# All eight gate/up row tiles of each expert in split form, in four pieces

## The chip, the cores and the metric

The kernel runs on one core of one Trainium2 chip. The metric is the device time of one execution in microseconds (us). Before the change the median of three runs is 520.29 us (519.58 to 520.34).

## What is computed

One layer of an encoder on 512 tokens of width 1024, all in float32. The front half (a combined projection, a pooling mixer, chunked attention, an S5 state space mixer, an output projection and a LayerNorm) is not touched by the change. The back half routes each token to two of 16 experts:

```python
def moe(h, combine, w_gate, w_up, w_down):
    out = jnp.zeros_like(h)
    for e in range(N_EXPERTS):
        a = jax.nn.silu(h @ w_gate[e]) * (h @ w_up[e])
        out = out + combine[..., e:e + 1].astype(h.dtype) * (a @ w_down[e])
    return out
```

`w_gate[e]` and `w_up[e]` are 1024 x 256, `w_down[e]` is 256 x 1024. The result of the layer is LayerNorm(ALPHA * h + moe + a gated embedding term). The kernel computes an expert only for the tokens that were routed to it: up to 128 of them in a slot tile of their own, with some spare tiles for experts that have more.

## The kernel before

**The expert loop.** Each of the 16 experts is one round. Its weights (3 MB) are loaded by SP into one of four buffers `ebuf`; its 128 tokens are gathered by POOL into `hg` (region_e). Then:

- TensorE (PE) turns the tokens, eight 128 x 128 transposes into the two banks `B_TOK` (`turn_tokens`, L1056).
- ScalarE (ACT) copies them out of the banks (`hgT_copy`, L717 to L719).
- PE multiplies them with gate and up together, 512 columns wide, in eight row tiles of 128 rows each (KD = 8), into one bank (`gate_up_split`, L1072 to L1085).
- ACT takes the silu (L732), VectorE (DVE) multiplies it by up (`gate_times_up`, L1516), PE turns the product (`turn_act`, L1090), and PE multiplies it with down (`down_split`, L1098).
- ACT copies the result out (`y_copy`, L751) and POOL scatters it to memory.

**Split form.** A float32 operand is cut into an upper part, a copy rounded to the type fp32r, and a lower part, the rest. A product then is three fp32r products: upper times upper, lower tokens times upper weights, upper tokens times lower weights. ACT makes the upper parts: `x_hi` of the tokens (`tokens_upper`, L718 and L719), `gu_hi` of gate and up (`gate_up_upper`, L726, in pieces of two row tiles), `act_hi` (L741), `dn_hi` of down (`down_upper`, L743). DVE makes the lower parts by a subtraction: `x_lo` (`tokens_lower`, L1522 and L1523), `gu_lo` (`gate_up_lower`, L1530, again a piece for two row tiles, written in place of the weights), `act_lo` (L1535) and `dn_lo` (`down_lower`, L1537). Before the change KS = 6: six of the eight row tiles are in split form, three pieces; the first two row tiles stay float32 products of float32 tokens (`hgT`, L717, and L1072). There is one `gu_hi`, one `x_lo` and one `dn_hi` for all experts, two `x_hi`.

**The order of each engine**, written out by hand (no planner), for expert e:

- PE: gate/up of e; transposes of the tokens of e + 1; down of e - 1, which waits for `act_lo` and `dn_lo` of e - 1 ahead of its first product; transposes of the product of e.
- ACT: silu of e; copies of the tokens of e + 1; `gu_hi` of e + 1, piece by piece; `act_hi` and `dn_hi` of e; `y_copy` of e - 1.
- DVE: product of e; `x_lo` of e + 1; `gu_lo` of e + 1, piece by piece; `act_lo` and `dn_lo` of e.

In the first round there is no down product. In the last one no transposes of tokens stand between gate/up and the down product of expert 14. The down product of expert 15 comes behind, in float32 (L1106).

Of the kernel before, what the change touches and what calls it, by code (L numbers as in the profile page):

```python
# [19 lines left out]
ALU = mybir.AluOpType  # L20
ACT = mybir.ActivationFunctionType
AX = mybir.AxisListType

P = 128
# [3 lines left out]
KD = D // P  # L28
# [12 lines left out]
EPS = 1e-5  # L41
NEG = -1.0e30
BIG = 3.0e38
KS = 6
CAP = P
OVER = 7
SLOT_TILES = NE + OVER
# [37 lines left out]
B_TOK, B_GU, B_ACT, B_DN = (4, 5), (3, 6), (7, 0), (1, 2)  # L85
# [6 lines left out]
def trunk(nc, io, out):  # L92
    with ExitStack() as ctx:
# [7 lines left out]
        start = -(-nc.sbuf_base // 32) * 32  # L101
# [70 lines left out]
        hgT = RG[:, 0:2048].rearrange("p (r k s) -> p r k s", r=2, k=KD)  # L172
# [17 lines left out]
        ebuf = [RA[:, 0:6144], RA[:, 6144:12288], RB[:, 0:6144], RC[:, 0:6144]]  # L190
# [8 lines left out]
        def over(name, cols, at):  # L199
            return nc.alloc_sbuf_tensor_at(name, [P, cols], F32R, offset=at)  # L200
# [3 lines left out]
        dn_lo = [over(f"down_lower{b}", 2 * D, E0[b] + 4 * 4096) for b in range(4)]  # L204
        gu_hi = over("gate_up_upper", KS * 2 * DE, H0)
        x_hi = [over(f"tokens_upper{r}", KS * P, G0 + 4 * (1024 * r + (KD - KS) * P)) for r in range(2)]
        x_lo = over("tokens_lower", KS * P, H0 + 4 * 4096)
        act_hi = [over(f"act_upper{r}", DE, C0 + 4 * (6144 + 768 * r + 512)) for r in range(2)]
        act_lo = [over(f"act_lower{r}", DE, C0 + 4 * (7680 + DE * r)) for r in range(2)]

        bank = [ctx.enter_context(nc.psum_tensor(f"bank{i}", [P, 512], F32)) for i in range(8)]
# [338 lines left out]
        def _(ac):  # L550
            a = nc.scalar
            n = [0]
# [161 lines left out]
            def hgT_copy(e, r):  # L714

                ac.wait_ge(S["pe_hgT"], e + 1)
                a.activation(hgT[:, r, 0:2, :], bank[B_TOK[0]][:, 0:2 * P].rearrange("p (k s) -> p k s", k=2), ACT.Copy)  # L717
                a.activation(x_hi[r][:, 0:2 * P], bank[B_TOK[0]][:, 2 * P:4 * P], ACT.Copy).then_inc(S["hgT_evac"], 1)  # L718
                a.activation(x_hi[r][:, 2 * P:6 * P], bank[B_TOK[1]][:], ACT.Copy).then_inc(S["hgT_evac"], 1)  # L719

            def gate_up_upper(b, loads):

                ac.wait_ge(S[f"e_in{b}"], 48 * loads)
                for c in range(KS // 2):
                    at = (KD - KS + 2 * c) * DE
                    a.activation(gu_hi[:].rearrange("p (u n) -> p u n", u=2)[:, :, 2 * c * DE:2 * (c + 1) * DE],  # L726
                                 ebuf[b][:, 0:4096].rearrange("p (u n) -> p u n", u=2)[:, :, at:at + 2 * DE], ACT.Copy).then_inc(S["gu_hi_set"], 1)

            def expert(e, b, loads, last=False):
                r = b % 2  # L730
                ac.wait_ge(S["pe_gu"], e + 1)
                a.activation(act_e[:, r, 0, :], bank[B_GU[r]][:, 0:DE], ACT.Silu).then_inc(S["silu_done"], 1)  # L732
                if not last:
                    hgT_copy(e + 1, 1 - r)
                    gate_up_upper((b + 1) % 4, loads if b < 3 else loads + 1)
                ac.wait_ge(S["pe_aT"], e + 1)
                if last:

                    a.activation(act_e[:, r, 2, :], bank[B_ACT[r]][:, 0:DE], ACT.Copy).then_inc(S["aT_hi"], 1)
                    return  # L740
                a.activation(act_hi[r][:], bank[B_ACT[r]][:, 0:DE], ACT.Copy).then_inc(S["aT_hi"], 1)  # L741
                ac.wait_ge(S[f"e_in{b}"], 48 * loads)
                a.activation(dn_hi[:], ebuf[b][:, 4096:6144], ACT.Copy).then_inc(S["dn_hi_set"], 1)  # L743
# [8 lines left out]

            ac.wait_ge(S["pe_pg"], 2 * NT)
            hgT_copy(0, 0)
            ac.wait_ge(S["ple_done"], 2 * NT)
            gate_up_upper(0, 1)
# [38 lines left out]
        def _(pe):  # L795
            mm = nc.tensor.matmul
# [268 lines left out]
            def gate_up_split(e, b, r):  # L1065

                out_ = bank[B_GU[r]][:].rearrange("p (u n) -> p u n", u=2)
                w = ebuf[b][:, 0:4096].rearrange("p (u k n) -> p k u n", u=2, k=KD)
                w_hi = gu_hi[:].rearrange("p (u k n) -> p k u n", u=2, k=KS)
                w_lo = gu_lo[b][:].rearrange("p (u k n) -> p k u n", u=2, k=KD)  # L1070
                for k in range(KD - KS):
                    mm(out_, hgT[:, r, k, :], w[:, k], start=(k == 0), stop=False)  # L1072
                C = KS // 2
                for c in range(C):
                    pe.wait_ge(S["gu_hi_set"], C * e + c + 1)
                    for k in (2 * c, 2 * c + 1):
                        mm(out_, x_hi[r][:, k * P:(k + 1) * P], w_hi[:, k], start=False, stop=False)  # L1077
                    if c == 0:
                        pe.wait_ge(S["gu_lo_set"], (C + 1) * e + 1)
                    for k in (2 * c, 2 * c + 1):  # L1080
                        mm(out_, x_lo[:, k * P:(k + 1) * P], w_hi[:, k], start=False, stop=False)  # L1081
                for c in range(C):
                    pe.wait_ge(S["gu_lo_set"], (C + 1) * e + c + 2)
                    for k in (2 * c, 2 * c + 1):
                        last = mm(out_, x_hi[r][:, k * P:(k + 1) * P], w_lo[:, KD - KS + k], start=False, stop=(k == KS - 1))  # L1085
                return last
# [80 lines left out]
        def _(dv):  # L1167
            v = nc.vector
            tt, ts, stt = v.tensor_tensor, v.tensor_scalar, v.scalar_tensor_tensor
            n = [0]  # L1170
# [67 lines left out]
            for lo, hi, by in ((2, 3, 1), (3, 5, 2), (5, 9, 4)):  # L1238
                w = hi - lo
# [56 lines left out]
            for k in range(6):  # L1296
                dv.wait_ge(S["pe_bxT"], k + 1)
                r, q = k // 3, 4 * (k % 3)
# [219 lines left out]
            def gate_up_lower(e, b):  # L1518

                dv.wait_ge(S["hgT_evac"], 2 * e + 2)  # L1520
                r = b % 2
                tt(x_lo[:, 0:2 * P], bank[B_TOK[0]][:, 2 * P:4 * P], x_hi[r][:, 0:2 * P], ALU.subtract)  # L1522
                tt(x_lo[:, 2 * P:6 * P], bank[B_TOK[1]][:], x_hi[r][:, 2 * P:6 * P], ALU.subtract).then_inc(S["gu_lo_set"], 1)  # L1523
                w = ebuf[b][:, 0:4096].rearrange("p (u n) -> p u n", u=2)
                w_lo = gu_lo[b][:].rearrange("p (u n) -> p u n", u=2)
                w_hi = gu_hi[:].rearrange("p (u n) -> p u n", u=2)
                for c in range(KS // 2):
                    dv.wait_ge(S["gu_hi_set"], KS // 2 * e + c + 1)
                    at = (KD - KS + 2 * c) * DE
                    tt(w_lo[:, :, at:at + 2 * DE], w[:, :, at:at + 2 * DE], w_hi[:, :, 2 * c * DE:2 * (c + 1) * DE], ALU.subtract).then_inc(S["gu_lo_set"], 1)  # L1530
# [8 lines left out]
            def step(e, b, last=False):  # L1539

                gate_times_up(e, b % 2)
                if not last:
                    gate_up_lower(e + 1, (b + 1) % 4)
                    lower_parts(e, b)

            gate_up_lower(0, 0)
            for e in range(4):
                step(e, e)
# [109 lines left out]
```

## Time and profile before

| | us |
|---|---|
| median of three runs | 520.29 |
| the profiled execution | 521.26 |
| its span, first to last instruction | 519.5 |
| silu of expert 0 starts (L732) | 328.75 |
| silu of expert 2 starts | 347.25 |
| silu of expert 15 starts | 473.51 |
| PE's last matmul starts, about | 481 |

The profile is one execution taken by the hardware profiler. PE is TensorE's matmuls and PEld its weight loads, which run beside them. In a timeline each row has the start, the duration, engine, line, operation, output<-input, and how many instructions follow each other in it (x3); a row of several spans from the first start to the last end. Instructions of one engine overlap a little, so the distance from one start to the next (the pitch) is what an instruction costs in a row, and it is shorter than its duration. A float32 matmul shows as two records, so four records of L1072 are two products. In brackets stands the idle time ahead of a row and what ended it.

### The profile page before, as it was taken

To read this page: it belongs to the slowest core of one execution; us is meant where nothing else is said; L and a number is where in the kernel's file an instruction comes from. 1 tells how busy PE (TensorE), PEld (TensorE's weight loads), DVE (VectorE), ACT (ScalarE), POOL (GpSimd) and SP (SyncE) were. 2 spreads that over 40 slices of the span, in tenths; PEclk is the share of its full clock that TensorE was granted. 3 is DMA by queue.
4 is the path that set the end of the run, shared out by engine and by line. 5 is a ranking of instruction groups with operands and counts; after the bars stand their busy time and mean duration, and the time that the engine had idled before them with its cause. 6 is when DMAs were issued, how large, how long until landed. Compare 5 with 4: busy or idle time off the path is not lost.

```text
span 519.5 us, 5052 instructions
## 1 busy us (share of the span) xinstructions
PE 468.2 (90%) x1774; PEld 278.1 (54%) x1774; DVE 317.1 (61%) x517; ACT 199.2 (38%) x336; POOL 140.9 (27%) x138
## 2 busy tenths in 40 slices
PE   6999999999989999999999998999999999998000
PEld 2444446656854454444345444777777777775000
DVE  0189996596694246676072413778778778774197
ACT  0310001405568500003000003678678678674061
POOL 5008503600396740002000640011221221211042
PEclk9999999999999999999998899999999999999755
DMA  8992001526789480012400024989999999700454
GB/s 269 379 315 40 0 0 42 64 50 202 230 316 400 178 355 40 40 42 98 185 1 1 0 46 183 353 312 365 370 358 399 362 363 393 283 39 26 146 212 162
DMA packets 37305, 98.96 MB, mean 190 GB/s; under 512 B 16961, under 2 KB 22673, under 8 KB 30865
## 3 DMA queue, kind: packets, MB, share of 16 engines
q1 hardware_dynamic: 28272, 88.50, 46.2%
q0 software_dynamic: 5088, 8.49, 4.6%
q10 hardware_dynamic: 3920, 1.66, 1.4%
q8 instruction: 13, 0.21, 0.2%
q14 instruction: 12, 0.09, 0.1%
HBM read 91.18 MB, written 14.17 MB: 203 GB/s over the span
## 4 chain that ended last, share of the span: by engine, by line
PE 86%; DVE 4%; ACT 4%; DMA 3%; issue 1%; SPq 0%; DVEq 0%; POOLq 0%; ACTq 0%
PE bank L1014 11%; PE bank L801 11%; PE bank L943 10%; PE bank L1098 8%; PE bank L1072 5%; PE bank L808 4%; PE bank L818 4%; PE bank L1077 4%; PE bank L1081 4%; PE bank L1085 4%; PE bank L831 3%; PE bank L1017 3%; PE bank L1056 3%; DVE region_f L1580 2%; PE bank L903 2%; PE bank L937 2%
## 5 line engine op out<-in xcount | busy, mean ns | idle before, releaser
L1014 PE MATMUL bank<-region_c,region_g 128*128 128x512 f32 x128 | 59.5, 620 | 0.0
L943 PE MATMUL bank<-region_b,region_e 128*128 128x512 f32 x128 | 56.3, 595 | 0.6 <-DVE region_f L1384 0.6
L801 PE MATMUL bank<-region_e,region_a 128*128 128x512 f32 x128 | 55.4, 594 | 0.0
L1014 PEld LDWEIGHTS bank<-region_c,region_g 128*128 128x128 f32 x128 | 25.1, 199 | 31.5 <-issue 31.4
L801 PEld LDWEIGHTS bank<-region_e,region_a 128*128 128x128 f32 x128 | 24.2, 190 | 30.6 <-issue 30.0
L943 PEld LDWEIGHTS bank<-region_b,region_e 128*128 128x128 f32 x128 | 23.8, 190 | 29.5 <-issue 28.1
L1077 PE MATMUL bank<-gate_up_upper,tokens_upper 128*128 128x512 f32 x96 | 36.2, 458 | 0.0
L468 POOL TENSOR_SCALAR region_b<-region_b,vec 128x1024 f32<-128x1024 f32 x8 | 23.3, 2932 | 37.8 <-DMA region_b<-in_w_out 37.8
L510 POOL DMA_INDIRECT expert_scratch<-region_g,inv_t x8 | 11.4, 1427 | 74.6 <-ACT region_g L751 74.6
L1081 PE MATMUL bank<-gate_up_upper,tokens_lower 128*128 128x512 f32 x96 | 29.8, 392 | 0.0
L698 ACT ACTIVATE region_h<-bank 128x512 f32<-128x512 f32 x8 | 4.8, 598 | 63.2 <-PE bank L1014 63.2
L1530 DVE TENSOR_TENSOR gate_up_lower<-region_a,gate_up_upper 128x1024 fp32r<-128x1024 f32 x24 | 28.0, 1221 | 0.0
L808 PE MATMUL bank<-region_e,region_a 128*128 128x512 f32 x48 | 22.9, 641 | 4.7 <-DMA region_a<-in_w_in 4.7
L1402 DVE TENSOR_TENSOR region_h<-region_h,bank 128x512 f32<-128x512 f32 x8 | 5.5, 687 | 35.4 <-PE bank L1017 30.7
L1384 DVE SCALAR_TENSOR_TENSOR region_f<-bank,rms_r,region_f 128x512 f32<-128x512 f32 x24 | 18.0, 751 | 12.6 <-PE bank L943 12.0
L1098 PE MATMUL bank<-down_upper,act_upper 128*128 128x512 f32 x60 | 24.6, 411 | 0.3 <-DVE down_lower L1537 0.3
L1085 PE MATMUL bank<-gate_up_lower,tokens_upper 128*128 128x512 f32 x96 | 24.5, 390 | 0.0
L510 POOL DMA_INDIRECT expert_scratch<-region_b,inv_t x8 | 10.5, 1310 | 50.1 <-ACT region_b L751 46.5
L726 ACT ACTIVATE gate_up_upper<-region_a 128x1024 fp32r<-128x1024 f32 x24 | 23.7, 1067 | 0.0
L1077 PEld LDWEIGHTS bank<-gate_up_upper,tokens_upper 128*128 128x128 f32 x96 | 18.1, 189 | 10.4 <-issue 4.5
L1098 PE MATMUL bank<-down_upper,act_lower 128*128 128x512 f32 x60 | 23.7, 394 | 0.0
L1098 PE MATMUL bank<-down_lower,act_upper 128*128 128x512 f32 x60 | 23.5, 391 | 0.0
(298 smaller groups left out, 937.8 us busy)
## 6 DMA issues: line engine op xcount, KB each, us to landing
region_a<-in_w_exp_gate SPq DMA_DIRECT2D x8, 1024.0 KB
region_a<-in_w_exp_up SPq DMA_DIRECT2D x8, 1024.0 KB
region_a<-in_w_exp_down SPq DMA_DIRECT2D x8, 1024.0 KB
region_a<-in_w_in SPq DMA_DIRECT2D x3, 1536.0 KB, 17.0
region_b<-in_w_out SPq DMA_DIRECT2D x1, 4096.0 KB, 13.9
region_c<-in_w_ple_gate SPq DMA_DIRECT2D x1, 4096.0 KB, 15.0
region_b<-in_w_exp_gate SPq DMA_DIRECT2D x4, 1024.0 KB
region_b<-in_w_exp_up SPq DMA_DIRECT2D x4, 1024.0 KB
```

The source lines that it names most:

```text
L468: g.tensor_scalar(w_o[:, k, :], w_o[:, k, :], vec[:, V_GAIN + k:V_GAIN + k + 1], None, ALU.mult).then_inc(S["wo_scaled"], 1)
L726: a.activation(gu_hi[:].rearrange("p (u n) -> p u n", u=2)[:, :, 2 * c * DE:2 * (c + 1) * DE], ebuf[b][:, 0:4096].rearrange("p (u n) -> p ...
L801: last = mm(bank[bank_i][:], w[:, k, m * P:(m + 1) * P], xT[:, k, :], start=(k == 0), stop=(k == KD - 1))
L808: last = mm(bank[m][:], w_ssm[:, k, m * P:(m + 1) * P], xT[:, k, :], start=(k == 0), stop=(k == KD - 1))
L943: last = mm(bank[WO_AT[half][group]][:], hdT[:, k, t * P:(t + 1) * P], w_o[:, k, half * 512:half * 512 + 512], start=(i == 0), stop=(i == ...
L1014: last = mm(bank[PG_AT[k % 2]][:], hT[:, c, t * P:(t + 1) * P], w_pg[:, c, cols], start=(c == 0), stop=(c == KD - 1))
L1072: mm(out_, hgT[:, r, k, :], w[:, k], start=(k == 0), stop=False)
L1077: mm(out_, x_hi[r][:, k * P:(k + 1) * P], w_hi[:, k], start=False, stop=False)
L1081: mm(out_, x_lo[:, k * P:(k + 1) * P], w_hi[:, k], start=False, stop=False)
L1085: last = mm(out_, x_hi[r][:, k * P:(k + 1) * P], w_lo[:, KD - KS + k], start=False, stop=(k == KS - 1))
L1098: last = mm(bank[B_DN[half]][:], x[r][:, k * P:(k + 1) * P], w[:, k * D + half * 512:k * D + half * 512 + 512], start=(i == 0), stop=(i == ...
L1530: tt(w_lo[:, :, at:at + 2 * DE], w[:, :, at:at + 2 * DE], w_hi[:, :, 2 * c * DE:2 * (c + 1) * DE], ALU.subtract).then_inc(S["gu_lo_set"], 1)
```

## The change

`KS` goes from 6 to 8. Everything that is sized by it grows: four pieces of `gu_hi` and `gu_lo` instead of three, `x_hi` and `x_lo` with eight tiles instead of six. The two float32 products of an expert are gone, and the float32 copy of two token tiles with them. ACT copies the tokens in two pieces of 512 columns instead of 256, 256 and 512; DVE subtracts them in two pieces of 512 instead of 256 and 512.

```diff
--- before.py
+++ after.py
@@ -41,7 +41,7 @@
 EPS = 1e-5
 NEG = -1.0e30
 BIG = 3.0e38
-KS = 6
+KS = 8
 CAP = P
 OVER = 7
 SLOT_TILES = NE + OVER
@@ -714,9 +714,8 @@
             def hgT_copy(e, r):
 
                 ac.wait_ge(S["pe_hgT"], e + 1)
-                a.activation(hgT[:, r, 0:2, :], bank[B_TOK[0]][:, 0:2 * P].rearrange("p (k s) -> p k s", k=2), ACT.Copy)
-                a.activation(x_hi[r][:, 0:2 * P], bank[B_TOK[0]][:, 2 * P:4 * P], ACT.Copy).then_inc(S["hgT_evac"], 1)
-                a.activation(x_hi[r][:, 2 * P:6 * P], bank[B_TOK[1]][:], ACT.Copy).then_inc(S["hgT_evac"], 1)
+                for u in range(2):
+                    a.activation(x_hi[r][:, 4 * u * P:4 * (u + 1) * P], bank[B_TOK[u]][:], ACT.Copy).then_inc(S["hgT_evac"], 1)
 
             def gate_up_upper(b, loads):
 
@@ -1065,16 +1064,13 @@
             def gate_up_split(e, b, r):
 
                 out_ = bank[B_GU[r]][:].rearrange("p (u n) -> p u n", u=2)
-                w = ebuf[b][:, 0:4096].rearrange("p (u k n) -> p k u n", u=2, k=KD)
                 w_hi = gu_hi[:].rearrange("p (u k n) -> p k u n", u=2, k=KS)
                 w_lo = gu_lo[b][:].rearrange("p (u k n) -> p k u n", u=2, k=KD)
-                for k in range(KD - KS):
-                    mm(out_, hgT[:, r, k, :], w[:, k], start=(k == 0), stop=False)
                 C = KS // 2
                 for c in range(C):
                     pe.wait_ge(S["gu_hi_set"], C * e + c + 1)
                     for k in (2 * c, 2 * c + 1):
-                        mm(out_, x_hi[r][:, k * P:(k + 1) * P], w_hi[:, k], start=False, stop=False)
+                        mm(out_, x_hi[r][:, k * P:(k + 1) * P], w_hi[:, k], start=(k == 0), stop=False)
                     if c == 0:
                         pe.wait_ge(S["gu_lo_set"], (C + 1) * e + 1)
                     for k in (2 * c, 2 * c + 1):
@@ -1519,8 +1515,8 @@
 
                 dv.wait_ge(S["hgT_evac"], 2 * e + 2)
                 r = b % 2
-                tt(x_lo[:, 0:2 * P], bank[B_TOK[0]][:, 2 * P:4 * P], x_hi[r][:, 0:2 * P], ALU.subtract)
-                tt(x_lo[:, 2 * P:6 * P], bank[B_TOK[1]][:], x_hi[r][:, 2 * P:6 * P], ALU.subtract).then_inc(S["gu_lo_set"], 1)
+                tt(x_lo[:, 0:4 * P], bank[B_TOK[0]][:], x_hi[r][:, 0:4 * P], ALU.subtract)
+                tt(x_lo[:, 4 * P:8 * P], bank[B_TOK[1]][:], x_hi[r][:, 4 * P:8 * P], ALU.subtract).then_inc(S["gu_lo_set"], 1)
                 w = ebuf[b][:, 0:4096].rearrange("p (u n) -> p u n", u=2)
                 w_lo = gu_lo[b][:].rearrange("p (u n) -> p u n", u=2)
                 w_hi = gu_hi[:].rearrange("p (u n) -> p u n", u=2)
```

In PE's order for expert 1 (`region_a` holds its float32 weights, `region_g` its float32 tokens) gate/up begins before the change so:

```order
L1090 MATMUL bank<-ident,region_c 128x128
L1072 MATMUL bank<-region_a,region_g 128x512 [waits a_ready,hgT_evac,e_in1]
L1072 MATMUL bank<-region_a,region_g 128x512
L1077 MATMUL bank<-gate_up_upper,tokens_upper_60 128x512 [waits gu_hi_set]
L1077 MATMUL bank<-gate_up_upper,tokens_upper_60 128x512
L1081 MATMUL bank<-gate_up_upper,tokens_lower 128x512 [waits gu_lo_set]
```

and with it so:

```order
L1086 MATMUL bank<-ident,region_c 128x128
L1073 MATMUL bank<-gate_up_upper,tokens_upper_60 128x512 [waits a_ready,gu_hi_set,hgT_evac,e_in1]
L1073 MATMUL bank<-gate_up_upper,tokens_upper_60 128x512
L1077 MATMUL bank<-gate_up_upper,tokens_lower 128x512 [waits gu_lo_set]
L1077 MATMUL bank<-gate_up_upper,tokens_lower 128x512
L1073 MATMUL bank<-gate_up_upper,tokens_upper_60 128x512 [waits gu_hi_set]
```

The first product of a round now also waits for the first piece of `gu_hi`; two float32 products ahead of it went, and six fp32r products come in further on.

DVE's order from the product of one expert to the next one, before:

```order
L1516 TENSOR_TENSOR region_c<-region_c,bank 128x256 [waits pe_aT,silu_done]
L1522 TENSOR_TENSOR tokens_lower<-bank,tokens_upper_60 128x256 [waits hgT_evac]
L1523 TENSOR_TENSOR tokens_lower<-bank,tokens_upper_60 128x512
L1530 TENSOR_TENSOR gate_up_lower_53<-region_c,gate_up_upper 128x2x512 [waits gu_hi_set] x3
L1535 TENSOR_TENSOR act_lower_64<-bank,act_upper_62 128x256 [waits aT_hi]
L1537 TENSOR_TENSOR down_lower_56<-region_b,down_upper 128x2048 [waits dn_hi_set]
```

and now:

```order
L1512 TENSOR_TENSOR region_c<-region_c,bank 128x256 [waits pe_aT,silu_done]
L1518 TENSOR_TENSOR tokens_lower<-bank,tokens_upper_60 128x512 [waits hgT_evac]
L1519 TENSOR_TENSOR tokens_lower<-bank,tokens_upper_60 128x512
L1526 TENSOR_TENSOR gate_up_lower_53<-region_c,gate_up_upper 128x2x512 [waits gu_hi_set] x4
L1531 TENSOR_TENSOR act_lower_64<-bank,act_upper_62 128x256 [waits aT_hi]
L1533 TENSOR_TENSOR down_lower_56<-region_b,down_upper 128x2048 [waits dn_hi_set]
```

The sequence is the same; one subtraction of tokens is wider and one more of weights stands ahead of the two that the down product waits for.

## Rows read from the trace of the kernel before

**Rows 1.** The page: busy time, and two costly groups (duration of one in ns).

```profile
PE 468.2 (90%) x1774; PEld 278.1 (54%) x1774; DVE 317.1 (61%) x517; ACT 199.2 (38%) x336; POOL 140.9 (27%) x138
...
L1530 DVE TENSOR_TENSOR gate_up_lower<-region_a,gate_up_upper 128x1024 fp32r<-128x1024 f32 x24 | 28.0, 1221 | 0.0
...
L726 ACT ACTIVATE gate_up_upper<-region_a 128x1024 fp32r<-128x1024 f32 x24 | 23.7, 1067 | 0.0
```

**Rows 2.** Busy time by engine, silu of expert 2 to silu of 14.

```profile
core 0: us, PE busy (x) PEld busy (x) DVE busy (x) ACT busy (x) POOL busy (x), PEclk, DMA share, GB/s
347.25:463.81 116.56, 116.56 (x530) 90.20 (x529) 89.88 (x96) 89.11 (x133) 27.89 (x23) 1.00 0.86 333
```

**Rows 3.** Timeline of ACT in one round in the middle (expert 6).

```profile
386.10 0.39 ACT L732 ACTIVATE region_c<-bank 128x256 f32<-128x256 f32 x1 [1.80 <-PE bank L1085]
386.98 0.38 ACT L717 ACTIVATE region_g<-bank 128x256 f32<-128x256 f32 x1 [0.49 <-PE bank L1056]
...
387.52 0.61 ACT L719 ACTIVATE tokens_upper<-bank 128x512 fp32r<-128x512 f32 x1
388.00 2.97 ACT L726 ACTIVATE gate_up_upper<-region_c 128x1024 fp32r<-128x1024 f32 x3
390.84 0.40 ACT L741 ACTIVATE act_upper<-bank 128x256 fp32r<-128x256 f32 x1
391.11 1.94 ACT L743 ACTIVATE down_upper<-region_b 128x2048 fp32r<-128x2048 f32 x1
392.91 1.10 ACT L751 ACTIVATE region_g<-bank 128x512 f32<-128x512 f32 x2
```

**Rows 4.** Timeline of DVE in the same round.

```profile
388.16 0.43 DVE L1522 TENSOR_TENSOR tokens_lower<-bank,tokens_upper 128x256 fp32r<-128x256 f32 x1 [1.22 <-ACT tokens_upper L719]
388.50 0.68 DVE L1523 TENSOR_TENSOR tokens_lower<-bank,tokens_upper 128x512 fp32r<-128x512 f32 x1
389.10 3.50 DVE L1530 TENSOR_TENSOR gate_up_lower<-region_c,gate_up_upper 128x1024 fp32r<-128x1024 f32 x3
392.52 0.42 DVE L1535 TENSOR_TENSOR act_lower<-bank,act_upper 128x256 fp32r<-128x256 f32 x1
393.08 2.29 DVE L1537 TENSOR_TENSOR down_lower<-region_b,down_upper 128x2048 fp32r<-128x2048 f32 x1
```

**Rows 5.** Timeline of PE and PEld in the same round.

```profile
386.69 0.48 PE L1098 MATMUL bank<-down_upper,act_upper 128*128 128x512 f32 x1
...
390.20 0.19 PEld L1072 LDWEIGHTS bank<-region_c,region_g 128*128 128x128 f32 x1 [0.24 <-issue]
...
391.06 0.19 PEld L1077 LDWEIGHTS bank<-gate_up_upper,tokens_upper 128*128 128x128 f32 x1 [0.24 <-ACT gate_up_upper L726]
...
394.02 1.32 PEld L1085 LDWEIGHTS bank<-gate_up_lower,tokens_upper 128*128 128x128 f32 x6
```

**Rows 6.** Timelines of ACT, DVE and PE in the first three rounds (experts 0 to 2).

```profile
321.33 0.39 ACT L717 ACTIVATE region_g<-bank 128x256 f32<-128x256 f32 x1 [2.06 <-PE bank L1056]
...
322.62 1.96 PE L1072 MATMUL bank<-region_a,region_g 128*128 128x512 f32 x4 [1.39 <-ACT tokens_upper L719]
...
328.75 0.39 ACT L732 ACTIVATE region_c<-bank 128x256 f32<-128x256 f32 x1 [2.13 <-PE bank L1085]
...
330.87 1.95 PE L1072 MATMUL bank<-region_a,region_g 128*128 128x512 f32 x4 [0.72 <-issue]
...
335.72 2.29 DVE L1537 TENSOR_TENSOR down_lower<-region_a,down_upper 128x2048 fp32r<-128x2048 f32 x1
...
338.16 0.47 PE L1098 MATMUL bank<-down_upper,act_upper 128*128 128x512 f32 x1 [0.33 <-DVE down_lower L1537]
...
338.47 0.39 PE L1098 MATMUL bank<-down_lower,act_upper 128*128 128x512 f32 x1
...
347.25 0.39 ACT L732 ACTIVATE region_c<-bank 128x256 f32<-128x256 f32 x1 [2.34 <-PE bank L1085]
```

**Rows 7.** Timeline of PE in the last round (expert 15).

```profile
473.31 0.40 PE L1098 MATMUL bank<-down_upper,act_upper 128*128 128x512 f32 x1
473.55 0.40 PE L1098 MATMUL bank<-down_lower,act_upper 128*128 128x512 f32 x1
```

## The prediction

> **What bounds the kernel now.** First the page's busy shares [rows 1]: PE 90% of the span, DVE 61%, ACT 38%. These are means over very different stages, and the change touches one, the expert loop. So next the busy time of that stretch [rows 2]: from the silu of expert 2 to that of 14 PE is busy for all of 116.56 us, twelve rounds of 9.713 us each, with the clock at its full 2.4 GHz. DVE is busy for 89.88 us of it (7.49 a round) and ACT for 89.11 (7.43). So PE sets the pace now, and both other engines have some 2.2 us of idle time a round. Whether these 2.2 us are there to be spent is the question, and shares can't answer it. Last the timelines of one round, to see what stands in line behind what.
>
> I count from the start of the silu of expert e, call it g(e); it marks the end of gate/up. D(e) is the start of the first down product of expert e, which PE reaches one round later, at g(e+1) + 0.59 (386.69 less 386.10) [rows 3, 5]. That is g(e) + 10.30. Ahead of D(e) DVE must have finished `down_lower` of e, and that has a long row of work in front of it, which is started by g(e) itself [rows 3, 4]. ACT begins the token copies at g + 0.88. DVE begins `tokens_lower` at g + 2.06 when the last copy has ended, `gate_up_lower` at 3.00, `act_lower` at 6.42, `down_lower` at 6.98, and ends at 9.27 (393.08 + 2.29). In the first round where PE did wait for it, PE's matmul came 0.15 us after that end (335.72 + 2.29 = 338.01, then 338.16) [rows 6]. So this chain would allow D at g + 9.42, and PE comes at 10.30: **the chain has 0.88 us to spare**, less than half of what the idle time seems to offer.
>
> **What the change does to PE.** Gone are two float32 products, four records with a pitch of 0.43 (390.20 to 391.06 is two) [rows 5]: 1.72 us. New are six fp32r products. Six of them in a row have a pitch of 0.226 ((1.32 - 0.19) / 5) [rows 5]; between pieces it is up to 0.23, so 1.37 us. PE saves 0.35 us a round, and its own round would be 9.36.
>
> **What it does to the chain.** Every added instruction is a wider or a further copy of one that the rows show.
> - ACT's token copies: before three, from 386.98 to 388.00, 1.02 us. A copy of 512 columns has a pitch of 0.48 (387.52 to 388.00), so two make 0.96. The copies end 0.06 earlier and `tokens_lower` starts at g + 2.00.
> - `tokens_lower`: before 0.34 + 0.60 (388.16, 388.50, 389.10) [rows 4], now 2 x 0.60 = 1.20. `gate_up_lower` starts at 3.20. The first `gate_up_upper` piece ends at 0.88 + 0.96 + 1.07 = 2.91, so it doesn't hold this up.
> - `gate_up_lower`: four pieces instead of three, pitch 1.14 ((3.50 - 1.22) / 2, with 1.22 from the page [rows 1]), 4.56 in all. ACT delivers a piece every 0.95 ((2.97 - 1.07) / 2), so DVE never waits. `act_lower` starts at 7.76.
> - `act_lower`: pitch 0.34, as for the other subtraction of 256 columns. Before, DVE then waited 0.22 for `down_upper` to end at 393.05. Now ACT starts `act_upper` at 4.74 - 0.06 + 0.95 = 5.63, `down_upper` at 5.90, and ends it at 7.84 [rows 3], 0.26 us ahead of DVE. So `down_lower` runs from 8.10 to 10.39, and D(e) can't be before **g(e) + 10.54**.
>
> PE would reach it at 9.36 + 0.59 = 9.95. It stands 0.59 us. Behind D(e) come the down products, the turned product and gate/up of e + 2: from 338.16 to 347.25, where PE had waited for DVE too, 9.09 us [rows 6], now 8.74. So g(e+2) = g(e) + 10.54 + 8.74 = g(e) + 19.28. **Two rounds take 19.28 us, where 19.43 were needed and PE alone would need 18.72.** The delay of g(e+2) relative to g(e+1) gives the odd experts the time that they lack, so one long round (about 9.9) and one of about 9.4 take turns.
>
> Other waits of a round: PE's 24 products of gate/up take 5.5 us and end ahead of g(e+1), so they begin no earlier than about g + 3.6 (9.36 less 5.5, and a little for the signal). The first upper piece is there at 2.91, `tokens_lower` at 3.28, and the four lower pieces by 4.4 to 7.9, while PE asks for the last one 22 products later, at about 8.6. None waits. `y_copy` now ends by about g + 8.9, ahead of the next silu. SP's loads and POOL's gathers hang on the same PE events as before and move with them.
>
> **The ends of the loop**, where no older work covers the new wait [rows 6].
> - Expert 0: PE waits for the tokens and begins at 322.62. Now it needs the first upper piece too: 321.33 + 0.96 + 1.07 + 0.15 = 323.51, 0.89 later. It saves 0.35. Each next piece comes 0.95 after the last, and PE uses one up in 0.92, so one weight load lies open, 0.08 (338.16 to 338.47 is 0.31 where 0.23 is usual). g(0) comes 0.62 us later.
> - Expert 1 has the same at g + 3.06 instead of 2.12; it ends hidden, as D(0) waits for the chain anyway. D(0) was at g(0) + 9.41 (there PE already waited, having a shorter round) and is now at + 10.54: 1.13 later.
> - D(0) to D(14) took 473.31 - 338.16 = 135.15 [rows 6, 7], and takes 7 x 19.28 = 134.96: 0.19 less. Before, this stretch had the last round's shortcut (no transposes ahead of D(14)) in it; now the chain sets D(14) and the shortcut gives nothing.
> - D(14)'s second product came 0.24 after the first (473.31, 473.55) [rows 7], behind an open load it comes 0.31 after: 0.07. What follows is unchanged.
>
> **Sum**: + 0.62 + 1.13 - 0.19 + 0.07 = + 1.6 us. The profiled execution took 521.26, 0.97 over the median, so 522.9 for it, and 520.29 + 1.6 = **521.9 us** for the median.
>
> The 1.6 is a small difference of large parts: PE alone saves 0.35 x 16 = 5.6. The Trainium skill (Perfetto Trace Analysis, section Identifying the Most-Contended Engine) has one find the engine with the highest occupancy and improve that one. By it the 5.6 us would count in full, about 514.7. The trace speaks against that, since 0.35 a round less on PE meets a chain with 0.88 to spare that grows by 1.12.
>
> **The rivals.** 0.2% of the time, 1.04 us, is about what a measurement of this kernel can tell from no change.
> - *PE still sets the pace: faster.* The chain would have to be 0.6 us shorter than I add up, for instance because the fourth piece overlaps a wait that I don't see. For it: PE is the engine that is full [rows 2]. Against: the chain's members are all in [rows 4] with one wait among them, 0.22 us, already used. Its price: g(0) + 0.62, g(1) another 0.67 (0.94 - 0.35 + 0.08), D(0)'s old wait, 0.33 of it shown and 0.58 with the weight loads, gone, 14 rounds at - 0.35: - 4.2 us, 516.1. Chance 0.08.
> - *No change to be seen.* The chain is on the path but a little shorter, by 0.07 to 0.2 us a pass. It is passed eight times (D(0), D(2) to D(14)), so 0.07 makes 0.6 us, + 1.0; 0.2 makes the sum 0. For it: pitches here are known to 0.01 and there are seven of them. Against: the same sum for the old chain gives D(0) and the idle times of DVE as they are. 520.8. Chance 0.24.
> - *ACT falls behind too: slower still.* `down_upper` ends only 0.26 ahead of DVE's need. If ACT's pieces or copies slide by more than that (the fourth piece makes DVE and ACT work beside each other for longer), all beyond it lengthens the chain: 0.3 a pass makes 2.4 us, 524.3. Against: ACT's pieces show 1067 ns in all rounds [rows 1]. Chance 0.08.
> - My forecast, 0.60, by itself from 521.3 to 522.7 (0.1 us a pass either way is 0.8).
>
> **How the numbers follow.** Faster by over 0.2%: the first rival, 0.08. Within 0.2%: the second, 0.24. Slower: the forecast and the third, 0.68. The range runs from 520.4, into the second rival, to 523.2, above the forecast's own; it leaves out the first, the third and the far end of the second, some 0.2.
>
> **What would show it.** In the changed profile: PE with idle time of about 0.6 us ahead of the first down product in every second round, released by DVE `down_lower`; silus that start 9.4 and 9.9 us apart in turn, 19.28 for two; DVE without idle time from `tokens_lower` to the end of `down_lower`, 8.4 us; the first gate/up product at about 323.5, released by `gate_up_upper`; D(0) 10.5 after the first silu. Even rounds of 9.36 with PE full would prove the first rival right; `down_lower` released by ACT the third; float32 records of gate/up in the loop would mean that the change does not do what it says, which the order already excludes.

## The result and the profile after

The changed kernel takes 523.82 us (median of four runs, 523.09 to 524.84) against 520.18 for the kernel before (four runs): a ratio of 1.0060, 95% interval 1.0034 to 1.0086, 3.6 us slower. In a later session with more runs of both it was 1.0057 (1.0040 to 1.0075). The prediction said 521.9 and at most 523.2. The direction held; the size was off by 1.9 us and the range missed the time. Of the 69 later runs of the kernel before, two took 533.75 and 1181.15 us at mean clocks of 0.919 and 0.403 and are left out of every ratio. The profiled execution took 524.84 us with a span of 523.1, 3.6 above the one of before in both.

First the loop itself. The page's busy times, to hold against [rows 1]:

```profile
PE 466.6 (89%) x1806; PEld 286.4 (55%) x1806; DVE 339.2 (65%) x533; ACT 213.3 (41%) x336; POOL 142.3 (27%) x138
```

The silus of experts 6 to 9 (ACT timeline), then DVE's row of work that the silu of expert 5 (379.61) starts, and PE's first down product of expert 5, which it reaches in round 6:

```profile
388.98 0.39 ACT L731 ACTIVATE region_c<-bank 128x256 f32<-128x256 f32 x1 [0.56 <-PE bank L1081]
...
398.87 0.38 ACT L731 ACTIVATE region_c<-bank 128x256 f32<-128x256 f32 x1 [1.10 <-PE bank L1081]
...
408.24 0.38 ACT L731 ACTIVATE region_c<-bank 128x256 f32<-128x256 f32 x1 [0.57 <-PE bank L1081]
...
418.12 0.38 ACT L731 ACTIVATE region_c<-bank 128x256 f32<-128x256 f32 x1 [1.08 <-PE bank L1081]
```

```profile
381.60 0.69 DVE L1518 TENSOR_TENSOR tokens_lower<-bank,tokens_upper 128x512 fp32r<-128x512 f32 x1 [1.16 <-ACT tokens_upper L718]
382.21 0.68 DVE L1519 TENSOR_TENSOR tokens_lower<-bank,tokens_upper 128x512 fp32r<-128x512 f32 x1
382.81 4.62 DVE L1526 TENSOR_TENSOR gate_up_lower<-region_b,gate_up_upper 128x1024 fp32r<-128x1024 f32 x4
387.35 0.42 DVE L1531 TENSOR_TENSOR act_lower<-bank,act_upper 128x256 fp32r<-128x256 f32 x1
387.68 2.28 DVE L1533 TENSOR_TENSOR down_lower<-region_a,down_upper 128x2048 fp32r<-128x2048 f32 x1
```

```profile
390.11 0.47 PE L1094 MATMUL bank<-down_upper,act_upper 128*128 128x512 f32 x1 [0.29 <-DVE down_lower L1533]
```

Two things are to be seen. The silus stand 9.89, 9.37 and 9.88 us apart: a long and a short round in turn, where all were 9.71 before [rows 2, 3]. And DVE runs from `tokens_lower` (381.60) to the end of `down_lower` (389.96) without a pause, 8.36 us; 0.15 later comes PE's first down product (390.11), which had waited for it. In the kernel before, DVE's last subtraction of [rows 4] ended at 395.37 and the product came at 396.41, 1.04 later. The 0.29 us in the bracket is less than the 0.6 forecast, as a product's duration is longer than its pitch; by starts, the product stands 1.13 us behind the silu (388.98 to 390.11), 0.54 more than the 0.59 of before.

Then the start of the loop. PE's timeline, two rounds, to hold against [rows 6], and with it D(14), to hold against [rows 7]:

```profile
323.30 0.70 PE L1073 MATMUL bank<-gate_up_upper,tokens_upper 128*128 128x512 f32 x2 [2.27 <-ACT gate_up_upper L725]
323.83 0.62 PE L1077 MATMUL bank<-gate_up_upper,tokens_lower 128*128 128x512 f32 x2
...
324.91 1.05 PE L1077 MATMUL bank<-gate_up_upper,tokens_lower 128*128 128x512 f32 x2
325.77 1.05 PE L1073 MATMUL bank<-gate_up_upper,tokens_upper 128*128 128x512 f32 x2
...
328.17 0.62 PE L1077 MATMUL bank<-gate_up_upper,tokens_lower 128*128 128x512 f32 x2
...
333.71 0.70 PE L1073 MATMUL bank<-gate_up_upper,tokens_upper 128*128 128x512 f32 x2 [1.65 <-ACT gate_up_upper L725]
...
336.34 1.05 PE L1073 MATMUL bank<-gate_up_upper,tokens_upper 128*128 128x512 f32 x2
...
341.68 0.48 PE L1094 MATMUL bank<-down_upper,act_upper 128*128 128x512 f32 x1
...
476.54 0.47 PE L1094 MATMUL bank<-down_upper,act_upper 128*128 128x512 f32 x1 [0.72 <-DVE down_lower L1533]
```

and the busy time by engine in stretches of the same time (the column PEclk is the granted clock, 1.00 is 2.4 GHz):

```profile
core 0: us, PE busy (x) PEld busy (x) DVE busy (x) ACT busy (x) POOL busy (x), PEclk, DMA share, GB/s
319.00:324.80 5.80, 3.53 (x17) 2.51 (x16) 3.93 (x6) 3.74 (x6) 0.98 (x1) 0.98 0.88 349
324.80:328.20 3.40, 3.40 (x10) 2.59 (x10) 3.27 (x3) 2.48 (x3) 0.00 (x0) 0.53 1.01 412
328.20:335.20 7.00, 5.30 (x27) 4.22 (x26) 2.97 (x5) 4.04 (x6) 0.00 (x0) 0.97 0.88 308
335.20:338.40 3.20, 3.20 (x10) 2.49 (x9) 3.20 (x3) 3.20 (x4) 0.00 (x0) 0.53 0.64 271
```

PE's idle time ahead of gate/up is 2.27 us in round 0 (1.39 before) and 1.65 in round 1 (0.72 before), released by `gate_up_upper` as forecast. But a little over 1 us after PE is busy again, pairs of products go from 0.62 to 1.05 us: the clock fell to its lower level, 1.2 GHz. Read in steps of 0.2 us, the granted clock is 0.50 from 324.55 to 327.96 and from 334.79 to 338.20, 3.4 us each time (the windows above are a little off these edges, so they show 0.53). In the kernel before it is 1.00 all through these rounds. The silu of expert 0 comes 10.67 us after the start of its token transposes (319.99 to 330.66), before it was 8.56 (320.19 to 328.75).

Where the 3.6 us came from, with the first token transpose as the start: D(14), the first down product of expert 14, was at + 153.12 (473.31 - 320.19) and is at + 156.55 (476.54 - 319.99), 3.43 later. Ahead of the loop the changed execution is 0.20 us shorter (319.99 against 320.19), and from D(14) to the end of the span it is 0.37 longer (46.56 against 46.19). Another execution of the same changed kernel (k8, below) takes 47.00 there, so I take these two for noise.

### The profile page after: what moved, and what is told of

The parts are those of the page before. It is cut to its first block, busy times and chain, and to the rows that moved or that the text cites. A ratio compares the mean times of both kernels' runs of the same rounds, so it can differ in the third digit from the quotient of the medians.

```text
span 523.1 us, 5164 instructions
## 1 busy us (share of the span) xinstructions
PE 466.6 (89%) x1806; PEld 286.4 (55%) x1806; DVE 339.2 (65%) x533; ACT 213.3 (41%) x336; POOL 142.3 (27%) x138
## 4 chain that ended last, share of the span: by engine, by line
PE 72%; DVE 17%; ACT 4%; issue 3%; DMA 3%; DVEq 0%; SPq 0%; POOLq 0%; ACTq 0%
PE bank L1013 11%; PE bank L800 11%; PE bank L942 10%; DVE gate_up_lower L1526 5%; PE bank L1094 5%; PE bank L807 5%; PE bank L817 4%; PE bank L1073 4%; PE bank L1077 3%; PE bank L1081 3%; DVE down_lower L1533 3%; PE bank L1016 3%; PE bank L830 2%; DVE region_f L1576 2%; ACT tokens_upper L718 2%
## 5 line engine op out<-in xcount | busy, mean ns | idle before, releaser
L1013 PE MATMUL bank<-region_c,region_g 128*128 128x512 f32 x128 | 57.9, 606 | 0.0
L1073 PE MATMUL bank<-gate_up_upper,tokens_upper 128*128 128x512 f32 x128 | 42.7, 416 | 3.9 <-ACT gate_up_upper L725 3.9
L1077 PE MATMUL bank<-gate_up_upper,tokens_lower 128*128 128x512 f32 x128 | 41.5, 407 | 0.0
L1526 DVE TENSOR_TENSOR gate_up_lower<-region_a,gate_up_upper 128x1024 fp32r<-128x1024 f32 x32 | 37.0, 1219 | 0.0
L510 POOL DMA_INDIRECT expert_scratch<-region_g,inv_t x8 | 13.0, 1629 | 77.1 <-ACT region_g L750 77.1
L1081 PE MATMUL bank<-gate_up_lower,tokens_upper 128*128 128x512 f32 x128 | 31.8, 390 | 0.0
L725 ACT ACTIVATE gate_up_upper<-region_a 128x1024 fp32r<-128x1024 f32 x32 | 31.2, 1060 | 0.0
L1073 PEld LDWEIGHTS bank<-gate_up_upper,tokens_upper 128*128 128x128 f32 x128 | 24.0, 198 | 8.9 <-issue 4.2
L1077 PEld LDWEIGHTS bank<-gate_up_upper,tokens_lower 128*128 128x128 f32 x128 | 25.2, 197 | 5.7
L1081 PEld LDWEIGHTS bank<-gate_up_lower,tokens_upper 128*128 128x128 f32 x128 | 24.0, 188 | 5.0
```

The lines of the kernel that those rows point to most:

```text
L510: gp.indirect_dma_start(out=ye_d, out_offset=bass.IndirectOffsetOnAxis(ap=idx, axis=0), in_=src, in_offset=None, bounds_check=2 * T - 1, o ...
L1013: last = mm(bank[PG_AT[k % 2]][:], hT[:, c, t * P:(t + 1) * P], w_pg[:, c, cols], start=(c == 0), stop=(c == KD - 1))
L1073: mm(out_, x_hi[r][:, k * P:(k + 1) * P], w_hi[:, k], start=(k == 0), stop=False)
```

## The experiments

Each ratio is to the kernel before in the same session. Below, a fall is a stretch at 1.2 GHz in the first two rounds. The profiled executions without one have mean clocks of 0.962 to 0.966, the three with falls 0.957. Of the other executions only the mean clock is known; I count those under 0.960 as having falls. That these lie in the first two rounds as well isn't shown, and the mean doesn't tell one fall from two.

| kernel | ratio (95%) | runs, of them with mean clock under 0.960 |
|---|---|---|
| changed, first session | 1.0060 (1.0034 to 1.0086) | 4, 4 |
| k8, changed again | 1.0057 (1.0040 to 1.0075) | 6, 5 |
| k8_fill | 1.0008 (0.9993 to 1.0022) | 12, 0 |
| k8_fill1 | 1.0026 (1.0006 to 1.0046) | 12, 5 |
| k6_wait | 1.0027 (1.0001 to 1.0053) | 12, 5 |
| k8_late | 0.9976 (0.9957 to 0.9996) | 12, 9 |
| k6_late | 0.9998 (0.9981 to 1.0015) | 12, 2 |
| k8_late_fill | 0.9928 (0.9912 to 0.9943) | 6, 0 |
| k8_late_fill_again | 0.9926 (0.9899 to 0.9953) | 6, 0 |
| k8_late_early_fill | 0.9951 (0.9935 to 0.9968) | 12, 0 |
| kernel before, in these three sessions | 1 | 27, 23 and 17; 0, 0 and 0 |

No edit but the last one touches what lies ahead of the loop, yet the first token transpose starts anywhere from 317.45 to 320.26 us in the profiled executions. The ratios seem to carry some of this: by its ratio k8_fill is 0.4 us over the kernel before, by its loop 1.4 (D(14) at + 154.55 from the first transpose, against + 153.12). So a ratio settles no more than about 1 us here, and sizes are best taken from the rows of the loop.

**PE kept busy in both gaps (k8_fill).**

```diff
+            def keep_busy(n):
+                for _ in range(n):
+                    mm(bank[B_DN[1]][:], ident[:], xh[:, 0, 0:512], start=True, stop=True)
...
             tokens_of(0, 1)
+            pe.wait_ge(S["ple_done"], 2 * NT - 1)
+            keep_busy(2)
...
             for e in range(4):
+                if e == 1:
+                    keep_busy(2)
                 expert(e, e, 1, first=(e == 0))
```

> The changed kernel, with PE kept busy in its two gaps at the start of the loop: two float32 products (ident times xh) into an idle bank ahead of gate/up of expert 0 and of expert 1. Theory A: of the 3.6 us that the change costs, 2.0 come from two stretches at half clock (1.2 GHz) that follow PE's longer idle times of 2.27 and 1.65 us in rounds 0 and 1. Without these gaps the granted clock stays 1.00, expert 0's silu comes 1.5 us earlier, D(0) is again 10.5 us behind it, and the time is 521.8. Rival B: the clock falls because of what PE runs there (fp32r products behind float32 ones), whatever stands in the gap: 0.53 in the same two stretches and 523.8. Both: the loop itself unchanged, two rounds in 19.3 us.

Measured: 1.0008, 0.5% less than the changed kernel and also less than the 521.8 us expected (1.003), by about the 1 us named above. PE's timeline at the start of the loop:

```profile
318.27 1.04 PE L1055 MATMUL bank<-ident,region_e 128*128 128x128 f32 x8
319.15 1.88 PE L1135 MATMUL bank<-region_f,ident 128*128 128x512 f32 x4
321.58 0.70 PE L1073 MATMUL bank<-gate_up_upper,tokens_upper 128*128 128x512 f32 x2 [0.55 <-ACT gate_up_upper L725]
...
323.05 0.62 PE L1077 MATMUL bank<-gate_up_upper,tokens_lower 128*128 128x512 f32 x2
...
337.92 0.47 PE L1094 MATMUL bank<-down_upper,act_upper 128*128 128x512 f32 x1 [0.77 <-DVE down_lower L1541]
```

All pairs of split products but the first of a round (0.70) take 0.62 to 0.64 us, the granted clock is 1.00 throughout, and the silu of expert 0 (327.42) comes 9.15 us after the start of the transposes, 1.52 earlier than in the changed kernel; D(0) is 10.50 behind it. D(14) comes 2.00 us earlier than in the changed kernel (+ 154.55 against + 156.55), as expected. None of 12 runs had a mean clock under 0.960. The filling does nothing but fill the gaps (all but 0.55 us of the one in round 0), so the falls hang on them. Rival B, that the kind of products alone brings them, is out: they are the same here.

**Only the added wait, in the kernel before (k6_wait).**

```diff
+                if isinstance(e, int) and e < 2:
+                    pe.wait_ge(S["gu_hi_set"], KS // 2 * e + 1)
                 for k in range(KD - KS):
```

> The kernel before (six split tiles, two float32 ones) with only the added wait: in rounds 0 and 1 PE also waits for the first piece of gate_up_upper before its first float32 product. Theory A: the two idle times grow by 0.9 us each, the clock falls behind them as in the changed kernel, and the time is 520.2 + 0.9 + 0.4 for the waits (the rest of round 1 is hidden by the chain that sets D(0)) and 1.7 to 3.4 for the clock: 523.2 to 524.9. Rival B (the kind of products makes the clock fall): clock 1.00, 521.5.

```profile
320.82 1.95 PE L1074 MATMUL bank<-region_a,region_g 128*128 128x512 f32 x4 [2.33 <-ACT gate_up_upper L726]
...
330.06 1.95 PE L1074 MATMUL bank<-region_a,region_g 128*128 128x512 f32 x4 [1.71 <-ACT gate_up_upper L726]
```

Measured: PE is idle for 2.33 and 1.71 us, close to the 2.27 and 1.65 of the changed kernel, and the profiled execution shows no fall (clock 1.00). The twelve runs fall into two groups: seven with a mean clock of 0.962 or 0.963, 519.67 to 521.74 us (middle 520.63), and five with 0.956 to 0.959, 523.18 to 526.28 (middle 524.3). In the same session none of 27 runs of the kernel before was under 0.960. So, as far as the mean clock tells, the wait by itself brings falls, but not in each execution. The runs with falls are where theory A put them (523.2 to 524.9), the others 0.9 us below what rival B gave (again the 1 us of the ratios: in the rows D(14) is 1.39 us later than before); the difference of 3.7 us is a little more than the 3.4 that I had allowed for two falls.

**The changed kernel again (k8).**

> The changed kernel again, in the same session as the kernel before and the variants. Theory A, as it stands after the first runs: behind idle times of 2.3 and 1.7 us the clock falls in some executions and not in others (the variant with only the added wait split into runs of mean clock 0.962 at 520.6 and of 0.956 to 0.959 at 524.3; in the one with the late wait 9 of 12 runs had 0.955 to 0.958). So here: most runs at 0.956 and about 2.8 us slower, if any, the others at 0.962 to 0.963; ratio to before 1.005 to 1.007. If the kind of products alone decided it (rival B), no run would show 0.962.

Five of six runs at 0.956 to 0.958, one at 0.962, 1.0057. That one, 522.14 us, is the profiled one, and it is what the prediction described: the silu of expert 0 comes 9.12 us after its transposes begin (318.92 to 328.04), and PE waits for DVE ahead of D(0):

```profile
318.92 1.05 PE L1055 MATMUL bank<-ident,region_e 128*128 128x128 f32 x8
...
322.24 0.70 PE L1073 MATMUL bank<-gate_up_upper,tokens_upper 128*128 128x512 f32 x2 [2.27 <-ACT gate_up_upper L725]
...
331.09 0.70 PE L1073 MATMUL bank<-gate_up_upper,tokens_upper 128*128 128x512 f32 x2 [1.65 <-ACT gate_up_upper L725]
...
338.54 0.47 PE L1094 MATMUL bank<-down_upper,act_upper 128*128 128x512 f32 x1 [0.81 <-DVE down_lower L1533]
...
473.40 0.47 PE L1094 MATMUL bank<-down_upper,act_upper 128*128 128x512 f32 x1 [1.10 <-DVE down_lower L1533]
```

D(14) is at 473.40 here, + 154.48 from the transposes: 1.36 us later than before, where the prediction had 1.56. The same kernel with falls has it at + 156.55, so **the two falls cost 2.07 us**. The gaps are the same 2.27 and 1.65 us in both. The whole times show less: the middle one of the five runs with falls is 523.13 us, 1.0 over this one run, which is within what single runs differ by.

**Only the gap of round 0 filled (k8_fill1).**

```diff
                 if e == 1:
-                    keep_busy(2)
+                    keep_busy(0)
```

> The changed kernel with PE kept busy only in the gap of round 0; the gap of 1.65 us in round 1 stays. Theory A: each gap has its own price. No fall in round 0 (1.5 us back where it fell), a fall in round 1 in some executions, where the chain to down_lower hides all but 0.5 us: ratio to before 1.001 to 1.003, and mean clocks of 0.959 and 0.962, none of 0.956. If only the longer gap makes the clock fall, none below 0.960.

```profile
331.84 0.70 PE L1073 MATMUL bank<-gate_up_upper,tokens_upper 128*128 128x512 f32 x2 [1.65 <-ACT gate_up_upper L725]
...
333.18 1.05 PE L1073 MATMUL bank<-gate_up_upper,tokens_upper 128*128 128x512 f32 x2
```

Measured: 1.0026; five of 12 runs under 0.960. The profiled one has no fall in round 0 and one in round 1, behind the gap of 1.65 us: silus at 328.79 and 339.17, 10.38 apart (8.89 in k8_fill), and D(0) at 339.77, 10.98 behind the first silu instead of 10.50. So the shorter gap is enough, and of its 1.5 us the chain hides all but 0.48, as expected. The mean clocks expected for one fall were not met: not 0.959 but 0.957 or 0.958 in four runs and 0.956 in one, the same as with two falls.

**The wait for `down_lower` put late (k8_late).**

```diff
...
-                    terms = [(k, x, w) for k in range(2) for x, w in ((act_hi, w_hi), (act_hi, w_lo), (act_lo, w_hi))]
...
+                upper = [(k, x, w_hi) for k in range(2) for x in (act_hi, act_lo)]
+                lower = [(k, act_hi, w_lo) for k in range(2)]
+                for terms in (upper, lower):
+                    if terms is lower:
+                        pe.wait_ge(S["dn_lo_set"], e)
...
-                    pe.wait_ge(S["dn_lo_set"], e)
+                    pe.wait_ge(S["dn_hi_set"], e)
```

> The changed kernel, with the eight down products that don't need down_lower ahead of the wait for it, and the four that do behind. Theory A: the loop is held by DVE's chain to down_lower, 0.6 us in every second round. With 1.8 us of products ahead of the wait the chain is covered, PE has no idle time, each round takes 9.36 us instead of 9.64, D(0) to D(14) takes 130.2 instead of 134.9, and the time is 523.8 - 4.6 = 519.2, with the two stretches at half clock still there. Rival C: DVE itself or ACT sets the rounds by being full, and the rounds stay at 9.6: 523.3.

Measured: 0.9976. From expert 1 to 12 the silus are 9.37 us apart each (339.66 to 442.70, 11 rounds), and PE's wait for `down_lower` is gone: in these rounds the chain was the bound. Rival C is out for them. But the last ones aren't 9.36: the silus of 12 to 14 are at 442.70, 452.76 and 462.90, 10.06 and 10.14 apart, and the last of these rows of ACT says why:

```profile
433.33 0.39 ACT L731 ACTIVATE region_c<-bank 128x256 f32<-128x256 f32 x1 [0.57 <-PE bank L1081]
...
442.70 0.38 ACT L731 ACTIVATE region_c<-bank 128x256 f32<-128x256 f32 x1 [0.57 <-PE bank L1081]
...
452.76 0.38 ACT L731 ACTIVATE region_c<-bank 128x256 f32<-128x256 f32 x1
...
462.90 0.38 ACT L731 ACTIVATE region_c<-bank 128x256 f32<-128x256 f32 x1
```

```profile
445.72 3.91 ACT L725 ACTIVATE gate_up_upper<-region_a 128x1024 fp32r<-128x1024 f32 x4 [1.06 <-DMA region_a<-in_w_exp_down]
```

The weights came late. The ratio gives 519.0 (0.9976 of 520.2), where 519.2 was expected, but that is partly luck: in the rows D(0) to D(14) takes 131.80 us and not 130.2, so D(14) comes 3.05 us earlier than in the changed kernel (+ 153.50 against + 156.55) and not 4.6. The late weights cost the difference. Of its twelve runs the middle one of the nine with falls is 520.29 us and of the three without 517.46, 2.8 less.

**The same in the kernel before (k6_late).**

> The kernel before (six split tiles) with the down products reordered, those with down_lower last. Theory A: its chain has 0.88 us to spare in the loop, so only D(0)'s wait of 0.6 us goes: rounds stay at 9.71, ratio 0.999. If the reordering were worth something by itself (fewer open weight loads, say), rounds would be shorter than 9.71 and the ratio 0.995 or less.

Measured: 0.9998, rounds of 9.71 as before. With six split tiles the chain isn't the bound of the rounds. Only D(0)'s wait went, as expected: D(0) is 8.84 us behind the first silu instead of 9.41, and D(14) 0.54 earlier, too little for the ratio to show. Two of 12 runs had a mean clock of 0.958 and 0.959, though PE's gaps in the profiled execution are 1.39 and 0.73 us, as in the kernel before; I don't know why.

**Both edits (k8_late_fill, and again).**

> Both edits. Theory A: clock 1.00, g(0) 1.5 us earlier, round 1 another 1.5 us shorter, since the chain no longer hides it, rounds of 9.36: 519.2 - 3.0 = 516.2. Rival B: as without the filling, 519.2. Rival C: 521.3.

> The variant with late wait and filling once more, beside others in one session, for its interval: ratio 0.993 to 0.995 (0.9928 before), all mean clocks at 0.960 or above.

Measured: 0.9928 and 0.9926. 0.9928 of 520.2 us is 516.5, where 516.2 was expected. In the rows D(14) is at + 150.44, 3.06 us earlier than in k8_late, for the 3.0 expected of the two falls. It beats both kernels, the one before by 0.7% and the changed one by 1.3%.

**Fewer bytes (k8_late_fill_half2).** This kernel leaves out half of the down weights of experts 4 to 15, so its result is not that of the layer. In k8_late_fill, too, two rounds are long (441.28, 451.55, 461.54), behind waits of 1.27 and 1.02 us for weights.

```diff
-                    sp.dma_start(ebuf[(e - 1) % 4][:, 4096:6144], ed_v[e + 3]).then_inc(S[f"e_in{(e - 1) % 4}"], 16)
+                    sp.dma_start(ebuf[(e - 1) % 4][:, 4096:5120], ed_v[e + 3][:, 0:1024]).then_inc(S[f"e_in{(e - 1) % 4}"], 16)
...
-                a.activation(dn_hi[:], ebuf[b][:, 4096:6144], ACT.Copy).then_inc(S["dn_hi_set"], 1)
+                w = 2048 if e < 4 else 1024
+                a.activation(dn_hi[:, 0:w], ebuf[b][:, 4096:4096 + w], ACT.Copy).then_inc(S["dn_hi_set"], 1)
...
-                tt(dn_lo[b][:], ebuf[b][:, 4096:6144], dn_hi[:], ALU.subtract).then_inc(S["dn_lo_set"], 1)
+                w = 2048 if isinstance(e, int) and e < 4 else 1024
+                tt(dn_lo[b][:, 0:w], ebuf[b][:, 4096:4096 + w], dn_hi[:, 0:w], ALU.subtract).then_inc(S["dn_lo_set"], 1)
```

> Late wait and filling, and for experts 4 to 15 the down weights are loaded by half only (512 of 1024 KB), with ACT and DVE cutting only that half; the down products run in full, over what the other half holds from earlier. In the variant with whole loads, rounds of 9.36 went up to 10.0 to 10.3 in two of the last three, with ACT waiting 1.0 and 1.3 us for a load of down weights and DMA busy for 0.98 of the stretch ahead. Theory D: with rounds of 9.36 the loads fall behind by bandwidth; with a sixth of the weight bytes gone they don't, every round from expert 2 on takes 9.36, and the span is 1.5 us shorter than 517.4. Rival: the long rounds come from something else near the end of the loop, and stay.

Measured: every round from expert 1 to 15 takes 9.36 or 9.37 us (337.00 to 468.12, 14 rounds), ACT waits for no load, and the span is 514.4 against 517.4 (3.0 less, of which 1.2 lie ahead of the silu of expert 0, 328.14 and 329.39). In the loop D(14) comes 1.54 us earlier (+ 148.90 against + 150.44), where 1.5 was expected. The windows of both, with whole loads first:

```profile
380.00:430.00 50.00, 50.00 (x246) 41.99 (x245) 46.62 (x49) 44.72 (x59) 13.18 (x10) 1.00 0.99 381
```

```profile
380.00:430.00 50.00, 50.00 (x245) 42.02 (x244) 41.75 (x50) 39.66 (x60) 12.14 (x10) 1.00 0.89 335
```

The last two columns are the DMA engines' share and GB/s: 0.99 and 381 with whole loads, 0.89 and 335 with a half. So with rounds of 9.36 the weight loads are, it seems, the next bound. The run alone doesn't prove it, as it took some 5 us of work off DVE and ACT in these 50 us as well (46.62 to 41.75 and 44.72 to 39.66); for the loads speaks that ACT's two waits in k8_late_fill were ended by them.

**The first piece ahead of the token copies (k8_late_early_fill).** On top of k8_late_fill, with one idle product instead of two in the gap of round 0.

```diff
             ac.wait_ge(S["pe_pg"], 2 * NT)
+            ac.wait_ge(S["pe_pp"], 2 * NT)
+            gate_up_upper(0, 1, range(1))
             hgT_copy(0, 0)
             ac.wait_ge(S["ple_done"], 2 * NT)
-            gate_up_upper(0, 1)
+            gate_up_upper(0, 1, range(1, KS // 2))
```

> Late wait and filling as before, and ACT makes the first piece of gate_up_upper of expert 0 ahead of its token copies, in time in which it waits for PE's transposes; one float32 filling product instead of two in round 0. Gate/up of expert 0 then waits for the token copies only, as in the kernel before: 0.9 us less than the variant with both edits (ratio 0.9928), so 0.991. If the copies start later because the piece delays them, the gain is under 0.5 us.

Measured: 0.9951, no better than without (D(14) at + 150.21, with 150.44 and 150.20 in the two profiled executions without); the 0.9 us didn't come. PE's timeline:

```profile
321.05 0.70 PE L1075 MATMUL bank<-gate_up_upper,tokens_upper 128*128 128x512 f32 x2 [0.62 <-ACT tokens_upper L718]
322.17 0.73 PE L1079 MATMUL bank<-gate_up_upper,tokens_lower 128*128 128x512 f32 x2 [0.42 <-DVE tokens_lower L1533]
```

Gate/up begins 0.78 us earlier relative to the transposes (2.54 behind them; 3.32 in k8_late_fill), but the third product then waits for `tokens_lower`, which hangs on the token copies and so isn't earlier, and the silu comes 9.00 us behind the transposes instead of 9.13. The wait changed its name.

## Why the prediction missed

Right, and by the right mechanism:
- *The chain.* D(e) at g(e) + 10.54 where DVE sets it: 10.50 without a fall (k8, k8_fill). 9.4 and 9.9 us in turn: 9.37 and 9.89. D(0) to D(14) 134.96: 134.86 with falls (476.54 - 341.68) and 134.86 without (473.40 - 338.54). (With falls PE waits for DVE at D(1), D(3) and so on, without them at D(0), D(2) and so on; the sum is the same.) k8_late shows that the chain is the bound, k6_late that it wasn't before.
- *PE's own round.* 9.36 forecast, 9.37 in k8_late.
- *The waits of rounds 0 and 1.* PE begins gate/up of expert 0 3.31 us after the transposes begin instead of 2.43, 0.88 later (0.89 forecast). The silu follows at 9.12 instead of 8.56 without a fall: + 0.56 for + 0.62.

**The step that failed** is the one on the ends of the loop. It priced the two new waits with durations at the full clock: g(0) 0.62 us later, D(0) another 1.13. In the profiled execution g(0) came 2.11 us later (10.67 against 8.56), since the clock fell behind the first gap, and D(0) 11.02 behind g(0), 1.61 more than before instead of 1.13, since it fell behind the second as well. That is 1.49 and 0.48, together 1.97 us, against the 2.07 of the comparison of two executions. 1.6 + 2.0 is the 3.6 measured. The prediction had no term for the clock: it read 1.00 in the steady stretch [rows 2] and carried it over to two rounds in which PE's idle times grew from 1.39 and about 0.72 us to 2.27 and 1.65. The case was in none of the rivals, so the range ended too low. The steady loop, on which most of the working was spent, was not where the miss was made.

Of the rivals, "PE still sets the pace" fell: PE's busy time did go from 468.2 to 466.6 us, and to 463.3 in the execution of k8 without falls, 4.9 less than before, and yet both were slower than before. The prediction set against this what the Trainium skill (Perfetto Trace Analysis, section Identifying the Most-Contended Engine) has one do, improve the engine with the highest occupancy. It left out that the same section of the Trainium skill has TensorE's headroom judged by the floating-point work done against the peak and by the busy share of its weight loads. By the second, PE (PEld, 90.20 of 116.56 us in [rows 2], 77%) stood no higher than DVE (89.88 us). "ACT falls behind too" came near in size (524.3) by another mechanism than its own: `down_lower` was never released late by ACT.

What stays open is when the clock falls. With equal gaps (2.3 and 1.7 us) it fell, by the mean clock, in 9 of 10 runs of the changed kernel, 9 of 12 of k8_late and 5 of 12 of k6_wait. With gaps of 1.39 and 0.72 us it fell in none of 67 runs of the kernel before, but k6_late, with such gaps too, has two of 12 under 0.960. So the longer gaps make falls far more frequent; that a fall never comes without them isn't shown. That filling them ends the falls of the changed kernel is shown by k8_fill. Whether the split products behind them make it more likely, or only the moment at which the gap comes, wasn't told apart. The Trainium skill (TensorE: Matmul & The Clock Gate, section What's actually happening) says that the clock is granted by how busy PE has been of late; the runs agree, in that the filling removes the falls. The same section of the Trainium skill says that the checks are not tied to the kernel's own start, so that one kernel can come out differently from run to run; the two groups of k6_wait agree with that too.

## What to carry to other kernels

Idle time of an engine isn't slack: follow the row of work from the event that starts it to the product that needs it, and compare the end with when the other engine comes; here 2.2 us of idle time a round held 0.88 us of slack. When a full engine gets less work, look for the longest wait of several semaphores ahead of a group of instructions, and let those go first that don't need the late one: it turned a mean of 9.63 us a round into 9.37, as long as the weights came in time. And where a change lengthens an idle time of TensorE, price the clock as well as the wait: in round 0, 0.9 us of waiting cost 1.5 more in a fall, and filling the gap with products whose result nobody uses removed it.

## What the runs showed of the hardware

- Idle times of PE of 2.27 and 1.65 us in an otherwise busy stretch were each followed, in the profiled executions of the changed kernel and of k8_late, by 3.4 us at a granted clock of 0.50 (fp32r products of 512 columns with a pitch of 0.43 instead of 0.23 us), in the profiled execution of k8 by none. The fall began only 1.1 to 1.3 us after PE was busy again, in k8_fill1 0.6 us. Behind 1.39 and 0.72 us (kernel before, k6_late) no profiled execution has one.
- With three loads of 1 MB, a gather and a scatter a round, the DMA engines were busy for 0.99 of the time at 381 GB/s with rounds of 9.37 us (k8_late_fill, 380 to 430 us), and two rounds near the end had to wait 1.0 to 1.3 us for weights.
